# Block-selecting attention run between the tiles of its own projection

### What does this kernel compute?

```python
q, kc, vc, ks, vs, kw, vw, gates = jnp.split(h @ w_in, np.cumsum(sizes).tolist(), axis=-1)
q = _apply_rope(_rms_norm(q.reshape(B, S, H, DH), q_gain), cos, sin)
kc, ks, kw = [_apply_rope(_rms_norm(k.reshape(B, S, G, DH), k_gain[i]), cos, sin)
              for i, k in enumerate((kc, ks, kw))]
...
kc = jnp.einsum('bnlgd,lde->bnge', kc[:, cidx] + cmp_pos[0][None, None, :, None, :], w_cmp[0])
vc = jnp.einsum('bnlgd,lde->bnge', vc[:, cidx] + cmp_pos[1][None, None, :, None, :], w_cmp[1])
...
p_c = _masked_softmax(jnp.einsum('bqghd,bngd->bqghn', qc, kc) * scale, ...)   # 15 compressed keys
p_s = _masked_softmax(jnp.einsum('bqghd,bqgmd->bqghm', qc, k_sel) * scale, ...)  # selected blocks
p_w = _masked_softmax(jnp.einsum('bqghd,bkgd->bqghk', qc, kwc) * scale, m_w)  # window
o = g[:, :, 0] * o_c + g[:, :, 1] * o_s + g[:, :, 2] * o_w
...
return out @ w_out
```

### What does the change do?

The tiles are put in the order 4, 5, 6, 8, 7, 0, 9, 1, 2, 3. The compression goes behind the fourth tile (keys and values both), the gates and the rest of the compression behind the fifth. Unit 0's scores go behind the eighth tile, S1 and F0 behind the ninth, S2, F1 and O0 behind the tenth, and then the other five units follow; VectorE's and ScalarE's programs follow this order. The heads are written to another buffer, because the projection's input is still being read, and every second head lets the output projection go on, which takes it in pairs. The split of the first two tiles of the output projection moves along.

```diff
@@ -83,6 +83,10 @@
              11: "O4 F6 O5 F7 O6 O7"}
 MOBA_BEHIND = {3: "S0", 4: "S1 F0", 5: "S2 F1", 6: "S3", 7: "O0 F2 S4", 8: "O1 F3 S5", 10: "O2 F4 S6 O3 F5 S7", 11: "O4 F6 O5 F7 O6 O7"}
 MOBA_BEHIND = {i: [(w[0], int(w[1])) for w in MOBA_BEHIND.get(i, "").split()] for i in range(12)}
+NSA_TILES = [4, 5, 6, 8, 7, 0, 9, 1, 2, 3]
+NSA_BEHIND = {7: "S0", 8: "S1 F0", 9: "S2 F1 O0",
+              10: "S3 S4 F2 O1 S5 F3 O2 S6 F4 O3 S7 F5 O4 F6 O5 F7 O6 O7"}
+NSA_BEHIND = {i: [(w[0], int(w[1])) for w in NSA_BEHIND.get(i, "").split()] for i in range(11)}
 SB_BEHIND = {i: [(w[0], int(w[1])) for w in SB_BEHIND.get(i, "").split()] for i in range(12)}
 Q0 = {}
 _n = 0
...
@@ -445,8 +449,12 @@
             steps.append(("linear", j))
         if j - 1 in tiles:
             steps.append(("sum", tiles.index(j - 1)))
-        if name == "nsa" and j == n:
-            steps += [("gate", 0), ("compress", 0)]
+        if name == "nsa" and j == 3:
+            steps += [("compress", 0)]
+        if name == "nsa" and j == 4:
+            steps += [("gate", 0)]
+        if name == "nsa":
+            steps += [(part, u) for what, u in NSA_BEHIND[j] if what == "S" for part in ("score", "score2")]
         if name == "moba":
             steps += [("score", u) for what, u in MOBA_BEHIND.get(j, []) if what == "S"]
     WOVEN[name] = steps
...
@@ -810,12 +817,14 @@
         in2 = nc.alloc_sbuf_tensor_at("in2", [P, 2, C, S], F32R, offset=arena0 + 4 * IN2)
         hh2, hl2 = in2[:, 0], in2[:, 1]
         INPUT = {"sb": (hh2, hl2), "moba": (hh2, hl2)}
+        HEADS_AT = {"nsa": (hh2, hl2)}
+        CMP = areas(IN2 + 2 * C * S, 32)[0]
 
         def lin_of(name):
 
             out = []
             for j, (q, m) in enumerate(zip(range(Q0[name], Q0[name] + dict(ORDER)[name]), LIN[name])):
-                j = SB_TILES[j] if name in ("sb", "moba") else j
+                j = SB_TILES[j] if name in ("sb", "moba") else NSA_TILES[j] if name == "nsa" else j
                 tokens = ((name in ("dilA", "dilB") and j % 6 >= 4) or (name == "nsa" and j in (7, 9))
                           or (name in ("sb", "moba") and j >= 8))
                 out.append((j, q, m, "t" if tokens else "f"))
...
@@ -830,13 +839,14 @@
         HID0 = {"mlp0": 1, "mlp1": 17, "mlp2": 33, "mlp3": 49}
         CS_N = 48
 
-        PAIRS = {"nsa": [(0, ("nsa_q", 0)), (2, ("nsa_q", 0)), (4, ("nsa_q", 0)), (6, ("nsa_q", 0)), (8, ("nsa_k", 0)),
-                             (12, ("nsa_k", 1)), (14, ("nsa_k", 2))],
+        PAIRS = {"nsa": [(2 * j, ("nsa_q", 0)) if j < 4 else {4: (8, ("nsa_k", 0)), 6: (12, ("nsa_k", 1)), 8: (14, ("nsa_k", 2))}[j]
+                         for j in NSA_TILES if j not in (5, 7, 9)],
                  "moba": [(2 * j, ("moba_q" if j < 4 else "moba_k", 0)) for j in SB_TILES if j < 8]}
 
         UNITS_OF = {"dilA": 8, "dilB": 8, "nsa": 8, "sb": 8, "moba": 8}
-        QKV_DONE = {"dilA": 1, "dilB": 2, "nsa": 3}
-        ROTATED = {p: 1 + max(i for i, (ch, _) in enumerate(PAIRS["moba"]) if ch // 2 % 4 == p) for p in range(4)}
+        QKV_DONE = {"dilA": 1, "dilB": 2}
+        NSA_ROTATED = {p: 1 + [ch for ch, _ in PAIRS["nsa"]].index(2 * p) for p in range(4)}
+        ROTATED = {p: POST0["moba"] + 1 + max(i for i, (ch, _) in enumerate(PAIRS["moba"]) if ch // 2 % 4 == p) for p in range(4)}
         HEAD0 = {"dilA": 0, "dilB": 4, "nsa": 0, "sb": 0, "moba": 0}
         NEXT = {"dilB": "dilo", "nsa": "nsao", "sb": "sbo", "moba": "mobao"}
...
@@ -1055,7 +1065,8 @@
                 for j, q, m, kind in lin_of(name):
                     if name == "convo" and j < 2:
                         continue
-                    linear(q, m, kind, parts_of=(version or name) if j == 0 else None, given_back="given_back" if name in HOISTED and j == 3 else None)
+                    linear(q, m, kind, parts_of=(version or name) if j == 0 else None, given_back="given_back" if name in HOISTED and j == 3 else None,
+                           at=HEADS_AT["nsa"] if name == "nsao" else (hh, hl))
                     if name in NORM_BEHIND and name not in HOISTED and j == 3:
                         norm_front(NORM_BEHIND[name])
 
...
@@ -1700,17 +1711,40 @@
                         outs(u - 1)
                 outs(n - 1)
 
-            def woven(name):
-                for (what, i), m in zip(WOVEN[name], range(LO[name], LO[name] + len(WOVEN[name]))):
-                    if what == "linear":
-                        linear(Q0[name] + i, m, lin_of(name)[i][3], parts_of=None if i else name)
-                    elif what == "sum":
-                        pe.wait_ge(ev("qk_sq"), POST0[name] + i + 1)
-                        mm(claim("lo", m), ones, Tb[0][:, 0:512], start=True, stop=True).then_inc(tile_ready["lo"], 1)
-                    elif what == "gate":
+            def selected_attention():
+                scores, flip, outs = attention("nsa")
+                lins, tiles = lin_of("nsa"), POST_TILES["nsa"]
+                tile_of = {j: m for j, q, m, kind in lins}
+
+                def evicted(j):
+                    pe.wait_ge(free("lo", tile_of[j]), tile_of[j] // 4 + 1)
+
+                def behind(i):
+                    if i - 1 in tiles:
+                        n = tiles.index(i - 1)
+                        pe.wait_ge(ev("qk_sq"), POST0["nsa"] + n + 1)
+                        mm(claim("lo", MSUM["nsa"][n]), ones, Tb[0][:, 0:512], start=True, stop=True).then_inc(tile_ready["lo"], 1)
+                    if i == 3:
+                        nsa_compress()
+                    if i == 4:
                         nsa_gate()
-                    else:
-                        nsa_compress()
+                        nsa_quarters()
+                    for what, u in NSA_BEHIND[i]:
+                        if what == "S":
+                            pe.wait_ge(ev("nsa_compressed"), 1)
+                            pe.wait_ge(ev("rotated"), NSA_ROTATED[u // 2])
+                            scores(u)
+                        elif what == "F":
+                            flip(u)
+                        else:
+                            evicted(7)
+                            evicted(9)
+                            outs(u)
+
+                for i, (j, q, m, kind) in enumerate(lins):
+                    linear(q, m, kind, parts_of="nsa" if i == 0 else None)
+                    behind(i)
+                behind(len(lins))
 
             def block_attention():
                 scores, flip, outs = attention("moba")
...
@@ -1749,12 +1783,13 @@
                     last = mm(t[32 * j:32 * j + 32, 0:P], KP[:, l, :], WC[0][:, l, :], start=l < 4, stop=l >= 28, skip_group_check=True)
                 last.then_inc(tile_ready["lo"], 1)
 
-            def nsa_compress_values():
                 t = claim("hi", HI["nsacmp"])
                 for l in range(32):
                     j = l % 4
                     last = mm(t[32 * j:32 * j + 32, 0:P], VP[:, l, :], WC[1][:, l, :], start=l < 4, stop=l >= 28, skip_group_check=True)
                 last.then_inc(tile_ready["hi"], 1)
+
+            def nsa_quarters():
                 t = claim("hi", HI["nsacmp"] + 1)
                 pe.wait_ge(ev("kcmp_flat"), 1)
                 mm(t[:, 0:2 * N_CMP], KCMP, FOUR[:, 0:2 * N_CMP], start=True, stop=True).then_inc(tile_ready["hi"], 1)
...
@@ -2273,8 +2308,8 @@
                     act.sem_inc(free("lo", m), 1)
                     fn(Tb[1][:, 0:512], Tb[1][:, 0:512], ACT.Exp, scale=-0.5).then_inc(ev("qk_rs"), 1)
 
+                exps, flips, out = attention(name)
                 if name == "moba":
-                    exps, flips, out = attention("moba")
                     wait_done(act, LAST_READ["mlp2"])
                 for i, (j, q, m, kind) in enumerate(lin_of(name)):
                     ready(act, "lo", m)
@@ -2286,26 +2321,34 @@
                     act.sem_inc(free("lo", m), 1)
                     if name == "nsa" and j == 5:
                         act.sem_inc(ev("nsa_values"), 1)
-                    if name == "nsa" or i < 11:
+                    if i < len(LIN[name]) - 1:
                         prep(q + PREP)
                     if i - 1 in tiles:
                         rooted(tiles.index(i - 1))
                     if i in tiles:
                         ch = PAIRS[name][tiles.index(i)][0]
                         fn(Tb[0][:, 0:512], QK[:, ch:ch + 2, :].rearrange("p c s -> p (c s)"), ACT.Square).then_inc(ev("qk_sq"), 1)
-                    if name == "moba":
-                        for what, u in MOBA_BEHIND[i]:
-                            {"S": exps, "F": flips, "O": out}[what](u)
-                if name == "moba":
-                    prep(Q0["mobao"] + 1)
-                    act.sem_inc(src_ready, 4)
-                    act.sem_inc(hh_ready, 4)
-                    return
-                m = LO["nsagate"]
-                ready(act, "lo", m)
```

(113 more changed lines are left out.)

### Where does the old version spend its time?

How to read it: one execution, slowest core, us unless ns; L and a number is a source line. 1 busy time by engine, 2 the same in 40 slices (tenths; PEclk the granted TensorE clock), 3 DMA queues, 4 the chain that set the end, 5 groups by cost and what they waited for, 6 DMA issues and landing times.

```text
span 2666.9 us, 51131 instructions
## 1 busy us (share of the span) xinstructions
PE 2539.4 (95%) x21671; PEld 2148.3 (81%) x21671; DVE 1514.5 (57%) x2060; ACT 1101.6 (41%) x1620; POOL 168.8 (6%) x173
## 2 busy tenths in 40 slices
PE   7899999999999999999999999999999899999999
PEld 5877777755569898855569899999999689988998
DVE  5868874311145556411127666666666766677665
ACT  2556553211134444211125544455444354455443
POOL 0034440000000302000000000000002000000000
PEclk9999998999999999999999999999999999999999
DMA  8601123479977373359996045544554535543453
GB/s 347 262 2 52 65 82 137 190 296 404 415 272 274 122 255 125 158 219 403 420 377 221 33 166 182 188 145 154 182 184 158 148 137 181 187 143 121 175 180 124
DMA packets 75177, 525.73 MB, mean 197 GB/s; under 512 B 8802, under 2 KB 12002, under 8 KB 12258
## 3 DMA queue, kind: packets, MB, share of 16 engines
q1 hardware_dynamic: 73824, 513.13, 51.3%
q10 hardware_dynamic: 1154, 9.72, 0.9%
HBM read 518.28 MB, written 1.05 MB: 195 GB/s over the span
## 4 chain that ended last, share of the span: by engine, by line
PE 79%; DVE 11%; DMA 4%; ACT 3%; issue 2%; SPq 0%; POOL 0%; DVEq 0%; ACTq 0%; PEldq 0%
PE ps L1443 14%; PE ps L1398 8%; PE ps L1505 6%; PE ps L987 5%; PE ps L989 5%; PE ps L988 5%; PE ps L1399 4%; DMA ring<-in_stream 3%; PE ps L1509 3%; PE ps L1537 2%; PE ps L1543 2%; DVE arena L2426 2%; DVE wl L2426 2%; DVE arena L2432 2%; PE ps L1569 2%
## 5 line engine op out<-in xcount | busy, mean ns | idle before, releaser
L2426 DVE TENSOR_TENSOR wl<-ring,wh 128x2048 fp32r<-128x2048 f32 x244 | 561.8, 2303 | 339.7 <-ACT wh L1829 324.4
L1829 ACT ACTIVATE wh<-ring 128x2048 fp32r<-128x2048 f32 x244 | 466.4, 1913 | 421.6 <-PE ps L1399 209.7
L1398 PE MATMUL ps<-hx,wh 128*128 128x512 f32 x1024 | 362.5, 396 | 1.3 <-DVE wl L2426 1.3
L1829 ACT ACTIVATE arena<-ps 128x512 f32<-128x512 f32 (+3 forms) x293 | 155.2, 541 | 420.2 <-PE ps L989 153.6
L987 PE MATMUL ps<-hx,wh 128*128 128x256 f32 x1072 | 307.9, 287 | 12.1 <-DVE wl L2426 6.2
L988 PE MATMUL ps<-hx,wl 128*128 128x256 f32 x1072 | 303.8, 283 | 0.0
L989 PE MATMUL ps<-hx,wh 128*128 128x256 f32 x1072 | 303.7, 283 | 0.0
L1443 PE MATMUL ps<-hidh,wh 128*128 128x256 f32 x1024 | 290.4, 284 | 1.0 <-DVE hidl L2426 1.0
L1443 PE MATMUL ps<-hidl,wh 128*128 128x256 f32 x1024 | 289.8, 283 | 0.0
L1443 PE MATMUL ps<-hidh,wl 128*128 128x256 f32 x1024 | 289.7, 283 | 0.0
L1399 PE MATMUL ps<-hx,wl 128*128 128x256 f32 x1024 | 287.1, 280 | 0.0
(11 more groups left out here) (320 smaller groups left out, 4880.4 us busy)
## 6 DMA issues: line engine op xcount, KB each, us to landing
ring<-in_stream SPq DMA_DIRECT2D x378, 1024.0 KB, 4.9
under<-in_stream SPq DMA_DIRECT2D x76, 1024.0 KB, 9.9
spare<-in_stream SPq DMA_DIRECT2D x30, 1024.0 KB, 12.3
arena<-in_wcmp ACTq DMA_DIRECT2D x2, 2048.0 KB, 11.7
arena<-arena SPq DMA_DIRECT2D x48, 71.0 KB, 4.6
arena<-in_lora ACTq DMA_DIRECT2D x1, 2048.0 KB, 12.3
arena<-in_atm ACTq DMA_DIRECT2D x1, 1697.0 KB, 7.0
x<-in_xT SPq DMA_DIRECT2D x1, 1024.0 KB, 5.0
```

The source lines that it names most:

```text
L1398: mm(o.rearrange("p (a s) -> p a s", a=2), w[0], hx[:, :, k, :], start=k == 0, stop=False, skip_group_check=True)
L1829: return nc.scalar.activation(out, in_, ACT.Copy)
L2426: return v.tensor_tensor(out, a, b, op)
```

### What were the times without the change?

| what | us |
|---|---|
| time, median of 3 runs | 2661.91 (2660.45 to 2664.34) |
| the profiled execution's own time | 2668.7 |
| its span | 2666.9 |
| TensorE busy, share of the span | 2539.4, 95% |
| VectorE busy | 1514.5, 57% |
| ScalarE busy | 1101.6, 41% |

### What was predicted before the run?

TensorE was taken to bound the stage while it projects and to be nearly full in steady attention; about 7 us removed against 8 to 9 us added, net about +2 us, gave 2664 us, range 2656.5 to 2670.

### Did it help?

New time over old: 1.0052, so slower.

The changed kernel takes 2676.79 us (median; 2671.48 to 2677.83), against 2661.91 us before: ratio 1.0052, 95% interval 1.0036 to 1.0068. It is slower, by 9.6 to 18 us.

A forecast was written before the change was run, and what follows sets the result against it.

The forecast's parts named there:

- The gain of about 7 us: What the change removes from the stage: idle start of attention, low clock after it, part of the output projection's idle; about 7 us.
- the idle start of the attention: At the start of attention TensorE idles 3.5 us; the change puts this behind projections.
- the slow clock behind it: Low clock after the starting idle goes: 1.4 us in one unit's scores, perhaps 1 more in the flips.
- the output projection's wait: Last stretch: the output projection may start on the first heads, saving about 1.3 of 2.4 us idle.
- The stall: TensorE idles some 6.4 us at unit 4's second half of scores, whose bank frees about 25 us after the ninth tile.
- The first scores' wait: The first scores wait about 1.7 us for their rotation.
- The sum of the losses: What the change adds to the stage, from the stall, the last rotation and the first scores' wait: about 8 to 9 us.
- the rotation behind the stall: The last rotation, 3.5 us, precedes the remaining units on VectorE.
- Gates and compression: Gate, compression and three units' scores only change place, neither removed nor added.
- The way to the slower end: About 2668 us if the 6.4 us stall lowers TensorE's clock, remaining units costing 3 to 4 us more; slower given 0.28.

### Why was the prediction wrong?

The prediction said no change, 2664 us in a range of 2656.5 to 2670; the kernel took 2676.79 us.

**The main cause.** The change puts one value tile ahead of the queries and another between them, so that a query tile stands last. Its root and rotation then lie behind the last tile, in one chain with the first units: mask on VectorE, exponentials and root on ScalarE, rotation, next mask and scaling on VectorE. With both value tiles put last and everything else as changed, the timed kernel is no longer shown to be slower than the kernel before: ratio 1.0007 (0.9994 to 1.0021) instead of 1.0052 (1.0036 to 1.0068). Four kernels separate the tile order from the places of the units (stage from the first matmul of the projection to that of the output projection, us; 121.0 in the kernel before):

| | units behind tiles 8 to 10 | all units behind the last tile |
|---|---|---|
| order of the change, a query tile last | 129.8 | 128.3 |
| both value tiles last | 123.5 | 118.1 |

In timed runs the same four have the ratios 1.0052, 1.0034, 1.0007 and 1.000 to the kernel before, in the order of the table's rows. The left column holds some of the clock: the gates and the tile behind them, the same 87 matmuls in all four, took 13.2 and 11.7 us there (granted clock 0.74 and 0.85) and 10.1 us in the right column (1.00), 3.1 and 1.6 us more. Without that the tile order costs 4.8 us with the units moved and 10.2 us with the units left behind the last tile. Placing the units between tiles then gains 1.6 us in the order of the change and costs 3.8 us with value tiles last, where VectorE has a weight split, a rotation and a unit for each tile. Such differences of single executions are small, and in the timed runs the intervals of the two columns overlap in both rows: that moving the units gains or costs something is not shown.

**The gain of about 7 us was right.** It was to come from the idle start of the attention (3.5 us), the slow clock behind it and the output projection's wait. Gone are 2.8 us of waiting in front of the first flip (a flip is a unit's transposes), 0.6 and 0.3 us in front of the first scores and the last small product, 0.9 us in front of the output projection, and 2.8 us by which the first flips and scores were slow (1.97, 3.44 and 1.48 us instead of 1.07, 1.93 and 1.07): 7.4 us.

**The stall was right in place and size.** Predicted was a wait of 6.4 us of TensorE at the second half of unit 4's scores, about 25 us after the ninth tile, because the bank that they write to comes free only with the root of the last pair; measured were 6.5 us, 26 us after it. The first scores' wait, predicted at 1.7 us, was 2.2 us.

**The sum of the losses failed: 8 to 9 us predicted, about 17 us measured.** The prediction named the rotation behind the stall and gave its length, 3.5 us, but put nothing into the sum for what follows the stall. Unit 4's second half of scores began at 1501.60 us, and unit 3's flip at 1510.66, 9.1 us later. TensorE's work between (half a score, a flip, a product, a score) takes 0.9 + 0.9 + 2.0 + 1.9 = 5.7 us in steady attention, so 3.4 us were lost there: the chain of waits runs through VectorE's rotation, unit 4's mask and unit 3's scaling. Other terms were missing: 0.8 us of waiting in front of the compression and 1.2 us in front of scores of units 2 and 4. Gates and compression were to change place only; here the gates and the tile behind them lost 3.1 us to the low clock, while the compression, which ran at the low clock in the kernel before, took 1.6 us less. With 6.5 and 2.2 the losses make 17.2 us; less 7.4 and 1.6, that is 8.2 of the 8.8 us by which the stage grew. The 3.1 us belong to this execution, not to the change, for three of the six traced kernels with early gates lost 1.6 us there and two nothing.

**The way to the slower end came in part, and did not set the time.** At 2668 us the stall was to lower the clock, for 3 to 4 us. The clock did fall (0.50 from 1501.60 to 1505.50 us), and TensorE took 8.7 us for those 5.7 us of work. But unit 3's flip then still waited 0.3 us for VectorE, so that the slow clock lay within VectorE's chain.

**TensorE's idle time was not the thing to fill.** With the flip and the product of earlier units moved in front of the stalled claim, the stage stayed at 129.9 us, and unit 3's flip began 57.9 us after the last matmul of the tile behind the gates, exactly as in the changed kernel. With the root moved ahead of unit 3's exponentials, which took the 6.5 us wait away, that flip came 3.8 us earlier, about the 3.7 us for which VectorE had been waiting, and 5.6 us of waiting came up in front of it; the stage was 3.6 us shorter, 1.5 of them by the clock at the gates.

**What stays open.** The stage explains 8.8 us; the timed difference is 9.6 to 18 us. The kernel with the flip and the product moved in front of the claim, whose stage is as long, is 1.0022 to 1.0053 times the kernel before, 5.9 to 14 us, so 9.6 to 14 us would fit both if the two are equally fast. The traced execution of the kernel before took 2668.7 us, more than its median, and some 4.4 us of its stage are the low clock (2.8 in the first flips and scores, 1.6 in the compression), so its own stage may be longer than usual; that was not tried. No kernel undid the early compression and gates or the output projection by pairs, so what each is worth is not shown. Nor was the order of the change tried with the last root and rotation ahead of the first units' work on both engines. The shortest stage, 118.1 us, did not make the program faster than the kernel before (1.000, 0.9985 to 1.0016).

### What carries over to other kernels?

When work is moved between the pieces of an earlier phase, add up each engine's program in its own order from the point of the move to the end, not TensorE's alone: the engine that looks two thirds free on average can be the one that carries split, rotation and softmax in the same ten microseconds. Put the pieces that need post-processing first and those that need none last, so that the chain behind the last piece is short; here that order was worth about 5 to 10 us of a stage of 121, and in timed runs the ratio fell from 1.0052 to 1.0007. A wait that one engine shows is worth only what the engine that releases it can do with the time. Before two traced stages are compared, compare a stretch in which they do the same work: here such a stretch took 10.1 to 13.2 us.

### What did the runs show of the hardware?

In the changed kernel's trace the granted clock fell while TensorE did the gates' small matmuls (0.77 on average over 6.5 us, with TensorE busy all the time) and stayed low into the next projection tile (0.69 over 6.2 us), so that the tile paid for it. That is not fixed by the program: the same 87 matmuls of gates and tile, behind the same work, took 13.2 us at a granted clock of 0.74 in this execution, 11.7 us at 0.85 in those of three other kernels, and 10.1 us at 1.00 in those of two. In the kernel before the clock was 1.00 over the gates (1469.40 to 1472.80 us) and 0.68 over the compression behind them (1472.80 to 1478.20). What decides it is not shown. Eight transposes took 1.95 us behind the 6.5 us of idling, at a granted clock of 0.50, and 1.07 us later, at 1.00, so that stretch was at the lower of the two levels. The Trainium skill, "TensorE: Matmul & The Clock Gate", in its Part 1 gives the engine two states, 1.2 and 2.4 GHz; the trace agrees, with nearly twice the time for the same transposes.

Compressing keys and values behind the fourth tile took 1.95 + 1.75 us, against 2.77 + 2.57 us behind the gates in the kernel before, in a stretch with a granted clock of 0.82 (after, the clock in the compression's stretch was 1.00).
